# Row-maximum products of an attention trunk as 64-row tiles on the two halves of TensorE's array

## The edit

The 12 pieces of a unit come in a new order. Each piece gets a side, the one with fewer key tiles so far in its slot: side 0 multiplies rows 0 to 63 of Q1 and K1, side 1 rows 64 to 127 of Q1 (Q2 in D) and K2. The sides of the first two units, of unit 2 and of the C units stay None, with products over all 128 rows. In X, Y and F units a maximum product now has the high part of the query alone (before: high part and remainder), and in D units both parts of the query with the high part of the key. The operands are laid out so that each half holds what it needs, with the row of maxima in row 0 of Q2; the scores have the same terms as before. A D unit has ten loads of 32 rows in place of six.

```diff
@@ -62,6 +62,10 @@
 SMALL = COL["eps"][1]
 
 
+CAUSAL = ((3, 0), (0, 0), (2, 0), (4, 0), (4, 1), (6, 1), (5, 0), (1, 0), (5, 1), (6, 0), (7, 0), (7, 1))
+BANDED = ((3, 0), (0, 0), (2, 0), (4, 0), (4, 1), (1, 0), (5, 0), (5, 1), (6, 1), (6, 0), (7, 0), (7, 1))
+
+
 class Unit:
 
 
...
@@ -76,10 +80,11 @@
             self.m, self.s = [None], [(0, 0, 0, 4), (1, 0, 4, 4)]
             return
         lo = (lambda t: max(0, t - 4)) if kind == "Y" else (lambda t: 0)
-        self.m = []
+        pieces = {}
         for t in range(NT):
             for c, k in enumerate(range(lo(t), t + 1, 4)):
-                self.m.append((t, c, k, min(4, t + 1 - k)))
+                pieces[t, c] = (t, c, k, min(4, t + 1 - k))
+        self.m = [pieces[tc] for tc in (BANDED if kind == "Y" else CAUSAL)]
         self.s = []
         for c in (1, 0):
             for j in range(4 * c + 4):
...
@@ -130,11 +135,15 @@
             if x.kind == "C":
                 x.set = self.units[x.n - 1].set
         self.end = slot + self.DEEP + 2
-        early[0].m_use, early[0].tp_use = list(range(12)), 12
+        early[0].m_use, early[0].tp_use, early[0].side = list(range(12)), 12, [None] * 12
         early[1].m_use, early[1].tp_use = [13], 14
         use, piece, cuts = 15, 0, 0
         for t in range(self.end):
+            load = [0, 0]
             for x, k in self.m_at.get(t, ()):
+                side = load[1] < load[0]
+                x.side = [*(x.side if k else []), None if x.kind == "C" or x.n == 2 else side]
+                load[side] += 0 if x.kind == "C" else x.m[k][3]
                 x.m_use = [*(x.m_use if k else []), use]
                 use += 1
             for x in self.tp_at.get(t, ()):
...
@@ -608,25 +618,30 @@
 
                 if x.kind == "D":
                     q0, k0 = (HD * x.head + g * P + 32 * x.u for g in (G_QD, G_KD))
-                    for b, (qp, kp_) in enumerate(((0, 0), (1, 0), (0, 1))):
-                        for dst, part, r0 in ((Q2, qp, q0), (K2, kp_, k0)):
-                            sp_.dma_start(dst[x.set][32 * b:32 * b + 32, :].bitcast(f32), T_r[part, r0:r0 + 32, :])\
-                               .then_inc(ld_in[x.set], 16)
+                    for dst, at_, part, r0 in ((Q1, 0, 0, q0), (Q1, 32, 1, q0), (K1, 0, 0, k0), (K1, 32, 0, k0),
+                                               (Q2, 64, 0, q0), (Q2, 96, 1, q0), (K2, 64, 0, k0), (K2, 96, 0, k0),
+                                               (Q2, 32, 0, q0), (K2, 32, 1, k0)):
+                        sp_.dma_start(dst[x.set][at_:at_ + 32, :].bitcast(f32), T_r[part, r0:r0 + 32, :])\
+                           .then_inc(ld_in[x.set], 16)
                     return
                 if x.kind == "F":
                     q0, k0 = G_QF * P + HD * x.head, G_KF * P + HD * x.head
                 else:
                     q0, k0 = G_QN * P + HD * x.head, (G_KS, G_KW)["XY".index(x.kind)] * P + HD * x.g
-                for dst, half, part, r0 in ((Q1, 0, 0, q0), (Q1, 1, 1, q0), (K1, 0, 0, k0), (K1, 1, 0, k0),
-                                            (Q2, 0, 0, q0), (K2, 0, 1, k0))[4 * (x.n == 2):]:
+                for dst, half, part, r0 in ((Q1, 0, 0, q0), (Q1, 1, 0, q0), (K1, 0, 0, k0), (K1, 1, 1, k0),
+                                            (K2, 1, 0, k0), (Q2, 1, 1, q0))[4 * (x.n == 2):]:
                     ins = sp_.dma_start(dst[x.set][HD * half:HD * half + HD, :].bitcast(f32), T_r[part, r0:r0 + HD, :])
-                    ins.then_inc(lx_in if x is PLAN.full[2] and dst in (Q1, K1) else ld_in[x.set], 16)
+                    ins.then_inc(lx_in if x is PLAN.full[2] and dst is not Q2 else ld_in[x.set], 16)
 
             def shift_row(x):
-                row = 96 if x.kind in "CD" else HD
                 sp_.wait_ge(mx_done, x.tp_use + 1)
-                sp_.wait_ge(aug_set[x.set], 2)
-                sp_.dma_start(Q2[x.set][row:row + 1, :].bitcast(f32).rearrange("o (t p) -> o t p", t=NT),
+                if x.kind == "C":
+                    sp_.wait_ge(maskc_set, 2)
+                    to = maskc[HD:HD + 1, :]
+                else:
+                    sp_.wait_ge(aug_set[x.set], 3)
+                    to = Q2[x.set][0:1, :]
+                sp_.dma_start(to.bitcast(f32).rearrange("o (t p) -> o t p", t=NT),
                               (shra if x.n < 2 else shr)[:, x.n % 3, :].bitcast(f32)).then_inc(row_in[x.n % 3], 16)
 
             for j in (3, 4, 5):
...
@@ -788,15 +803,15 @@
             pool.wait_ge(xn_done, NT)
             nc.gpsimd.memset(blk[:], 0.0).then_inc(blk_zero, 1)
             pool.wait_ge(blk_zero, 5)
-            nc.gpsimd.memset(kc2[HD:P, :].bitcast(f32), 0.0).then_inc(kc2_set, 1)
+            nc.gpsimd.memset(kc2[0:HD, :].bitcast(f32), 0.0).then_inc(kc2_set, 1)
             pool.wait_ge(kc2_set, 1)
-            nc.gpsimd.memset(kc2[96:97, :].bitcast(f32), 1.0).then_inc(kc2_set, 1)
-            pool.wait_ge(kc2_set, 2)
 
             def augment(u):
-                nc.gpsimd.memset(Q2[u][HD:P, :].bitcast(f32), 0.0).then_inc(aug_set[u], 1)
-                nc.gpsimd.memset(K2[u][HD:P, :].bitcast(f32), 1.0).then_inc(aug_set[u], 1)
+                nc.gpsimd.memset(Q2[u][0:HD, :].bitcast(f32), 0.0).then_inc(aug_set[u], 1)
+                nc.gpsimd.memset(K2[u][0:HD, :].bitcast(f32), 0.0).then_inc(aug_set[u], 1)
                 pool.wait_ge(aug_set[u], 2)
+                nc.gpsimd.memset(K2[u][0:1, :].bitcast(f32), 1.0).then_inc(aug_set[u], 1)
+                pool.wait_ge(aug_set[u], 3)
 
             pool.wait_ge(pe_did, PEV.of("hv"))
             augment(3)
...
@@ -1052,8 +1067,10 @@
             spread(0)
             pair_of_groups(4)
             act.wait_ge(pe_did, PEV.of("ok"))
-            copy(kc1[:, P:], PS[:, 6, 0:HD])
-            AC.did("c1k", copy(kc1[:, 0:P], PS[:, 6, 0:P]))
+            copy(kc1[0:HD, P:], PS[0:HD, 6, 0:HD])
+            copy(kc1[0:HD, 0:P], PS[0:HD, 6, 0:P])
+            copy(kc2[HD:P, P:], PS[HD:P, 6, 0:HD])
+            AC.did("c1k", copy(kc2[HD:P, 0:P], PS[HD:P, 6, 0:P]))
             hidden_T("v")
             spread(1, 2)
             pair_of_groups(5)
...
@@ -1101,6 +1118,8 @@
                 if slot_ == 1:
                     act.wait_ge(b_free, 4 + 32)
                     copy(identr[:], ident)
+                    copy(picks[0:HD, :], ident[0:HD])
+                    copy(picks[HD:HD + 1, :], ones[HD:HD + 1, :])
                     copy(trimr[:], C("tris"), scale=NEG).then_inc(trim_set, 1)
                 if 0 <= slot_ - PLAN.diff0 - 2 < 16 and (slot_ - PLAN.diff0) % 2 == 0:
                     wo_high((slot_ - PLAN.diff0 - 2) // 2)
...
@@ -1906,8 +1925,8 @@
             pair_of_groups(6)
             spread(5, 6)
             def loaded(x):
-                f = PLAN.full.index(x)
-                return 96 * ((f - 1) // 3 + 1) - 64 * (x.set < 2) if f else 96
+                before = sum(160 if y.kind == "D" else 96 for y in PLAN.full if y.set == x.set and y.n <= x.n)
+                return before - (64, 80, 0, 0)[x.set]
 
             def operands(x):
                 q1, k1 = (Q1[3], K1y) if x.n == 2 else (Q1[x.set], K1[x.set])
...
@@ -1941,7 +1960,13 @@
                     ins.then_inc(m_ready, 1)
                     return
                 t, c, k0, nk = x.m[k]
-                q_, k_ = (q2[0:96], k2[0:96]) if x.kind == "D" else (q1[:], k1[:])
+                lower, upper = slice(0, HD), slice(HD, P)
+                if x.side[k] is None:
+                    q_, k_ = q1[:], k1[:]
+                elif x.side[k] == 0:
+                    q_, k_ = q1[lower], k1[lower]
+                else:
+                    q_, k_ = (q2 if x.kind == "D" else q1)[upper], k2[upper]
                 edge = x.kind == "F" and k0 + nk == t + 1
                 ins = mm(PS[:, bank, 0:nk * P], q_[:, t * P:(t + 1) * P], k_[:, k0 * P:(k0 + nk) * P],
                          start=True, stop=True)
...
@@ -1962,11 +1987,11 @@
                 q1, q2, k1, k2 = operands(x)
                 if k == 0:
                     pe_.wait_ge(row_in[x.n % 3], 16 * (x.n // 3 + 1))
-                    pe_.wait_ge(aug_set[s], 2)
+                    pe_.wait_ge(aug_set[s], 3)
                     if x in PLAN.full[1:3]:
                         pe_.wait_ge(ld_in[s], loaded(x))
                 if k == 0 and x.kind == "C":
-                    pe_.wait_ge(kc2_set, 2)
+                    pe_.wait_ge(kc2_set, 1)
                     pe_.wait_ge(maskc_set, 2)
                     pe_.wait_ge(trim_set, 1)
                 if n < 3:
...
@@ -1976,14 +2001,14 @@
                 o = PS[:, n % 3, 0:nt * P]
                 q = slice(t0 * P, (t0 + nt) * P)
                 if x.kind == "D":
-                    ins = mm(o, k2[0:97, j * P:(j + 1) * P], q2[0:97, q], start=True, stop=True)
+                    ins = mm(o, k2[:, j * P:(j + 1) * P], q2[:, q], start=True, stop=True)
                 elif x.kind == "C":
```

(25 more changed lines are left out.)

## The computation

```python
# Hybrid attention: 8 sparse heads (compressed, selected and window branch), 4 forgetting heads,
# 4 differential heads (two softmax maps each), then top-2 of 32 experts.
def win_block(args):                       # window branch of a sparse head
    s = jnp.einsum('bghqd,bgkd->bghqk', qb, kb) * scale - slopes * dist
    p = _masked_softmax(s, mask)
    return jnp.einsum('bghqk,bgkd->bghqd', p.astype(vb.dtype), vb)
...
def blk(args):                             # a forgetting head
    s = jnp.einsum('bhqd,bhkd->bhqk', qb, kh) * scale + (cb[..., None] - cum[:, :, None, :])
    p = _masked_softmax(s, pb[:, None] >= kpos[None, :])
    return jnp.einsum('bhqk,bhkd->bhqd', p.astype(vh.dtype), vh)
...
def blk(args):                             # a differential head, d = 32
    s = jnp.einsum('bhiqd,bhikd->bhiqk', qb, kh) * scale - slopes * dist
    p = _masked_softmax(s, dist >= 0)
    attn = p[:, :, 0] - lam_full * p[:, :, 1]
    return jnp.einsum('bhqk,bhkd->bhqd', attn.astype(vh.dtype), vh)
```

## Where the time went without the edit

| | |
|---|---|
| time, median of 3 runs | 1215.21 us (1213.35 to 1217.25) |
| profiled execution, span from first to last instruction | 1207.4 us |
| TensorE busy, matmuls | 1099.9 us (91%) |
| TensorE busy, weight loads | 898.5 us (74%) |
| VectorE busy | 596.5 us (49%) |
| ScalarE busy | 381.1 us (32%) |
| GpSimd busy | 211.4 us (18%) |
| TensorE on the chain of waits that ended last | 75% of the span |
| granted TensorE clock, mean | 0.962 |

### Its profile

One profiled execution on the slowest core, in us unless ns is written; L12 is line 12 of the kernel. 1 busy time (PEld: TensorE's weight loads), 2 busy tenths in 40 slices (PEclk: granted clock), 3 DMA queues, 4 the chain that ended last, 5 costly groups with the idle time before them and its releaser, 6 DMA issues.

```text
span 1207.4 us, 29635 instructions
## 1 busy us (share of the span) xinstructions
PE 1099.9 (91%) x12090; PEld 898.5 (74%) x12090; DVE 596.5 (49%) x1584; ACT 381.1 (32%) x693; POOL 211.4 (18%) x460
## 2 busy tenths in 40 slices
PE   6999899999999999999999899959999999999930
PEld 5989788777788888888777688848777777776710
DVE  5341344224666666665685434474443433333338
ACT  6321112221555555544777122200111111111112
POOL 1030000000523332321484000010110000000031
PEclk9999999999999999999999899968999999999975
DMA  9020755371657887863421422169999999999656
GB/s 356 18 87 16 283 162 157 109 222 70 164 134 198 210 217 186 216 144 81 116 58 26 158 97 96 70 221 360 385 380 373 405 376 374 385 384 370 225 179 267
DMA packets 69431, 251.59 MB, mean 208 GB/s; under 512 B 22225, under 2 KB 30321, under 8 KB 59441
## 3 DMA queue, kind: packets, MB, share of 16 engines
q1 hardware_dynamic: 59376, 219.54, 54.3%
q0 software_dynamic: 6112, 16.79, 4.2%
q10 hardware_dynamic: 3808, 13.37, 2.9%
HBM read 205.34 MB, written 49.15 MB: 211 GB/s over the span
## 4 chain that ended last, share of the span: by engine, by line
PE 75%; DMA 10%; DVE 6%; issue 3%; POOL 2%; ACT 1%; SPq 1%; POOLq 0%; DVEq 0%; ACTq 0%
PE PS L2153 13%; PE PS L1829 12%; PE PS L2007 9%; PE PS L2161 8%; PE PS L2089 7%; PE PS L1818 6%; DMA wdn<-in_wdn 5%; PE PS L1985 4%; PE PS L1946 4%; PE PS L1986 3%; PE PS L2144 2%; DMA wst<-in_wt 1%; DMA k<-T_d 1%; PE PS L1864 1%; PE PS L1979 1%
## 5 line engine op out<-in xcount | busy, mean ns | idle before, releaser
L2153 PEld LDWEIGHTS PS<-XT,wgu 128*64 128x64 f32 x4352 | 185.7, 140 | 33.6 <-issue 32.3
L1090 ACT ACTIVATE pt<-PS,cst 128x512 f32<-128x512 f32 (+3 forms) x288 | 167.2, 650 | 108.5 <-PE PS L1986 82.6
L2153 PE MATMUL PS<-XT,wgu 128*64 128x96 f32 x4352 | 192.2, 250 | 7.6 <-issue 5.1
L1398 DVE CUSTOM_DVE_ANT_0 junkm<-PS,cst 128x512 f32<-128x512 f32 (+3 forms) x276 | 133.5, 531 | 77.5 <-PE PS L1946 75.4
L2007 PEld LDWEIGHTS PS<-V,pt 128*64 128x64 f32 x3840 | 121.7, 138 | 22.5 <-issue 10.4
L2007 PE MATMUL PS<-V,pt 128*64 128x65 f32 x3840 | 137.4, 225 | 0.1
L2161 PE MATMUL PS<-wdn,aT 128*96 128x512 f32 x272 | 122.7, 593 | 1.0 <-DVE YO L1723 0.9
L1829 PE MATMUL PS<-hTh,wth 128*128 128x512 f32 x256 | 102.7, 401 | 4.5 <-DVE wtl L1245 4.5
L1829 PE MATMUL PS<-hTh,wtl 128*128 128x512 f32 x256 | 100.6, 393 | 0.0
L1829 PE MATMUL PS<-hTl,wth 128*128 128x512 f32 x256 | 100.3, 392 | 0.0
L1709 DVE TENSOR_SCALAR ge<-PS 128x192 f32<-128x192 f32 x34 | 12.2, 358 | 164.3 <-PE PS L2153 164.3
(11 more groups left out here) (275 smaller groups left out, 1654.8 us busy)
## 6 DMA issues: line engine op xcount, KB each, us to landing
wgu<-in_wgu SPq DMA_DIRECT2D x34, 2048.0 KB, 14.0
wdn<-in_wdn SPq DMA_DIRECT2D x34, 1024.0 KB, 23.7
q<-T_d SPq DMA_DIRECT2D x58, 256.0 KB, 4.3
k<-T_d SPq DMA_DIRECT2D x58, 256.0 KB, 5.4
Y_d<-YO ACTq DMA_DIRECT2D x34, 384.0 KB, 10.1
wst<-in_wt SPq DMA_DIRECT2D x16, 512.0 KB, 6.6
T_d<-thi SPq DMA_DIRECT2D x16, 512.0 KB, 2.6
T_d<-tlo SPq DMA_DIRECT2D x16, 512.0 KB, 3.9
```

The costliest lines, as they stand in the source:

```text
L1090: ins = nc.scalar.activation(pt[:, (n + 2) % 6, 0:nt * P], PS[:, n % 3, 0:nt * P], ACT.Exp, scale=C("slopes", h, h + 1), bias=C("kb", w, w ...
L1398: V_.tensor_tensor_reduce(out=junk_[:, 0:L], in0=PS[:, bank, 0:L], in1=tab, scale=1.0, scalar=-3e38, op0=ALU.add, op1=ALU.max, accum_out=m ...
L2153: ins = mm(PS[h * HD:(h + 1) * HD, 2 + p, f * CAP:(f + 1) * CAP], wgu[q][:, c, lo:lo + HD], XT[:, p, c, :], start=(c == 0 and f == 0), sto ...
```

## Timing with the edit

Run time went up by 2.4%.

The changed kernel takes 1241.96 us (1240.16 to 1243.59, 4 runs) against 1214.28 us for the kernel before (4 runs, 1209.70 to 1217.25). The ratio is 1.0244, 95% interval 1.0217 to 1.0270. The prediction was 1208 us, so direction and size both missed. The profiled execution after took 1240.7 us, with a span of 1238.9 us (before 1207.4) and a mean granted clock of 0.954 (before 0.962).

A forecast was written before the change was run, and what follows sets the result against it. TensorE was taken to set the pace in the attention stage. From 1215.2 us, pairs take off 8 us and ScalarE and VectorE add 1 us, giving 1208 us, with a range of 1200 to 1216 us.

The forecast's parts named there:

- pairs of half products in the selected and window units: Attention stage, 14 large selected and window units: 64-row maximum products on alternating array halves save 0.6 us each, 8 us.
- gave 1 us back: ScalarE and VectorE, closer to their limit after the change, take back about 1 us.
- the forgetting heads: Four forgetting heads: almost no gain, since their mask product uses the whole array and separates the pairs.
- The halves of the array do work side by side: Maximum products: row halves overlap as column halves seem to in value products, bounding the gain at 1.3 us a unit.
- The step on the D units: Differential heads: ten loads instead of six need 4.4 us, delay maxima two units later and cancel the pairs' gain.

## Review

### Why the prediction was wrong

The change made the kernel 27.7 us slower (1214.3 to 1242.0 us). The prediction, 1208 us, won 8 us by pairs of half products in the selected and window units, gave 1 us back, and put nothing on the new order and nothing on the forgetting heads. Its first failed step is the order, its second the price of the switch between half and whole array.

**The main cause: the new order of the maximum products, 13.6 us.** The prediction treated the change as one of array halves and loads and didn't ask what the order does. A unit's transpose of maxima takes the PSUM bank of the next unit's first maximum product and waits until VectorE has read it. With a product of four key tiles first, that read takes 0.69 us instead of 0.29 us, and TensorE waited there 19.9 us where it had waited 2.4 us. The new order alone, put into the old kernel, took it from 1211.1 to 1224.6 us; the old order, put back into the changed kernel, took it from 1242.0 to 1228.3 us. With only the first two products swapped, so that one key tile comes first, the wait fell to 7.2 us and the window and selected units took their old time again (81.8 us for three heads before, 85.2 with the change, 81.9 with the swap). The whole kernel took 1233.9 us with the swap, 8 us less than with the change. Why the old order gives 5.6 us more than the swap isn't shown.

**The second cause: masks between half products, 7 us.** The prediction said that the four forgetting heads would gain almost nothing, since their mask product separates the pairs. They lose. Eight of the twelve maximum products of such a head, now over 64 rows, are followed by a mask product over 128, and each such switch keeps the two apart: from a one-tile product to its mask it is 0.26 us, not 0.06. With the mask cut to the same half the kernel went from 1228.3 to 1221.4 us, and the stretch of the four forgetting heads (from the last Y unit's row of maxima to the last F unit's) from 60.2 to 52.9 us. With these units' products and masks all over the whole array it took 53.2 us, so the pairs gain nothing there either way.

**The halves of the array do work side by side, but the 8 us for it weren't won.** Three weight loads that took 0.53 us with all products on one side took 0.30 us on two, and the kernel with one side was 6.8 us slower (1248.7 against 1242.0 us). But the prediction set the gain against products of the old kind, at no price for the switch to half products. In the old kernel the first maximum product's weights followed the scores at once; with half products the load side sat idle 0.36 us first in the group read, and 15 times for 4.7 us in all over three heads. Over three heads, 24 slots with such a group, half products without pairs cost 4.1 us (0.17 us a slot), and pairs give back 3.6 us. In the old order three heads took 82.4 us with half products and 81.9 us with whole ones. The Trainium skill, TensorEngine Tiling (Array Packing), section Key Properties, says: "Mode switching requires drain". The trace agrees with that rule: the 0.36 us of idle load side here, and 0.25 us from a mask to the next product.

**The step on the D units fits the old order; in the new one it can't be told apart.** The prediction had the ten loads of a D unit, up from six, hold up the maxima and so cancel the pairs' gain. In the kernel before, the stretch from the last F unit's row of maxima to the seventh D unit's took 82.1 us. With half products and ten loads in the old order it took 81.7 us, and 82.2 and 83.7 us in the two kernels built on that one. Loads and pairs together thus changed little, and neither was measured alone. In the changed kernel it took 91.1 us. The new order alone, in the old kernel with its six loads, gave 85.3 us, with the same 7.5 us of waits at the transposes (2.4 us before). In the other 5.8 us are waits for loads of k, 2.4 us at five of the units (none in this stretch before), and a granted clock of 0.91 (0.98 before, and with the new order alone); how they share it isn't shown.

**A part that went in with the layout.** The first C unit's row of maxima used to be sent at 301.3 us, ahead of the operand loads. It now goes into the mask tile and was sent at 310.2 to 312.4 us in the six profiles that have it so, behind the loads. TensorE waited 0.9 to 2.1 us for it, and in four of these six profiles it ran at 1.2 GHz (a granted clock of 0.5) for about 14 us after. With the row early again the kernel took 1218.4 instead of 1221.4 us; against the kernel before as measured beside each that is 2.2 us, and the intervals of the two ratios overlap.

The account: 13.6 (order) + 7 (masks) + 2 to 3 (late row) of 28 us, or 31 us against the later runs of the kernel before. The last 7 us, 1218.4 against 1211.0 us, weren't settled. The granted clock of those runs is nearly the same (0.959 to 0.963, and 0.960 to 0.964 before). Part is the rest of the switches in X and Y units (0.5 us in three heads, so an estimated 1 to 2 us in eight). In the profile of that last kernel, its slowest run, 4.2 us lie ahead of the first Y unit's row, 4.0 in the X, C and Y stretch, 1.8 in the F and 1.6 in the D stretch, and none behind. The D units' loads were not varied alone.

### What to carry to other kernels

Before reordering work that rotates through a few buffers, ask who takes the buffer of the first item of the new group, and keep the item that is read fastest in that place. Price small tiles of the array with their switches: gather all products of one shape, masks and all; in groups of three between other shapes the pairs here only paid for the way in. Judge a pairing gain against the old shape, not against the unpaired new one.

### What the runs showed of the hardware

- Matmuls over 64 rows on the two halves of the array, into different banks, overlap: groups of 4, 1 and 3 key tiles went from 0.71 us with all on one half to 0.47 us on two, from the first weight load to the next group's.
- At a change of shape from 128 to 64 rows the next weight load did not start early: 0.36 us of idle load side, against none between products of 128 rows. Alternating between half products and whole-array masks, 8 of 12 products with a mask, cost 7 us over four heads.
- A product over 64 rows alone is hardly faster than one over 128: on one side eight key tiles took 0.71 us from the first weight load to the values' (0.09 us a tile), whole products with nine 0.85 us (0.09 us a tile).
- Rests of like size were followed by different clocks. With all half products on one side TensorE rested 0.6, 0.6 and 0.9 us between 312.8 and 316.9 us, and its granted clock was 0.50 (1.2 GHz) from 317 us to about 330. In the changed kernel it rested 0.6, 0.8 and 1.0 us between 315.0 and 319.2 us, and the clock stayed at 1.00. From 316 to 332 us it did 108 matmuls in the first profile and 203 in the second.
